# Splitting the gated activations where they are made, and not where they are read, in a float32 decoder layer

## The chip, the cores and the metric

One core of one Trainium2 chip runs the whole layer in one launch. The metric is the device time of one execution, in microseconds (us), as the median over several runs.

## The reference

The change touches the last part of the layer, the gated feed-forward block and the final norm. All values are float32.

```python
def layer_tail(x, o_a, o_b, lp):
    ...
    h = rmsnorm(x, lp['norm2_g'])
    return x + (jax.nn.silu(h @ lp['w_gate']) * (h @ lp['w_up'])) @ lp['w_down']
...
    y_prompt = rmsnorm(xp, final_norm_g)
    y_sample = rmsnorm(xs, final_norm_g)
```

There are 1024 prompt tokens and 8 sample tokens, the model width is 1024, and w_gate, w_up and w_down have 2816 inner columns or rows.

## The kernel before

Every float32 product is made of three TensorE products: each operand is split into a high part, rounded to the type fp32r, and a low part, the rest, and high x high, high x low and low x high are added up. Each large product is also computed by a seven-product scheme on 2 x 2 blocks, so sums of blocks are formed first. Phase one goes through 22 units (a unit is 256 columns of w_gate, even, or w_up, odd); in each, TensorE runs seven roles `i` on two token halves `s`, ScalarE and VectorE take the results out of PSUM, ScalarE rounds the next unit's weights and GpSimd makes their low parts. After each pair of units the seven activation sums are stored to DRAM, unsplit, before the next odd unit may overwrite them. The down phase has 12 passes over six groups of stored activations (two passes for each group, one for each token half); each loads seven blocks, splits them with ScalarE, GpSimd and VectorE, multiplies them with split sums of w_down, and VectorE adds every product in PSUM to an accumulator in SBUF. The order of work on an engine is the order of its program, and semaphores tie the engines together; a transfer queue, that of SyncE, issues in its own program order too.

Of the kernel before, what the change touches and what calls it, by code (L numbers as in the profile page):

```python
# [26 lines left out]
P = 128  # L27
# [4 lines left out]
NB = 8  # L32
# [89 lines left out]
def build_program(nc, A, C, O):  # L122
# [2278 lines left out]
    act_dram = nc.dram_tensor("act_scratch", (NJ, 2, P, 7, 256), F32, kind="Internal").ap()  # L2401
# [17 lines left out]
    c_in, c_in_0 = x_in[0:7], 32  # L2419
    c_high, c_high_0 = k_turned, 2 * NT  # L2420
    c_low_pool, c_low_pool_0 = kT_ready, 2 * NT
    c_low_dve, c_low_dve_0 = v_kept, 2 * NT
# [186 lines left out]

    def store_act(sp, j):  # L2610
        sp.wait_ge(act_sum, act_sum_0 + 4 * j + 4)
        sp.wait_ge(act_done, act_done_0 + 3 * j + 3)
        sp.wait_ge(taken_dve, taken_dve_0 + take_number(2 * j + 1, 6, 1))
# [15 lines left out]
    c_part = [a_part, [[rounded(f"c{i}_{part}", [P, 512], "x_all", c_word[1][i] + 512 * part) for part in range(2)]  # L2629
                       for i in range(7)]]  # L2630
    x1_s, y_s, y_s_low = w_at(3072, [D]), w_at(4160, [D]), w_at(5184, [D])
    sq_y = w_at(41320, [512]).bitcast(BF16)
    FINAL = [0, 1, 4, 5, NT, 2, 3, 6, 7]

    act_s_ready, y_s_done, y_s_moved = sem("act_s_ready"), sem("y_s_done"), sem("y_s_moved")
    y_squared, y_inv, y_normed = sem("y_squared"), sem("y_inv"), sem("y_normed")
    y_stored = [sem("y_stored0"), sem("y_stored1")]
    D_PLAIN = {0: (0, 0), 3: (1, 1), 5: (1, 0), 7: (0, 1)}
    D_SUMS = {1: 1, 2: 2, 4: 3, 6: 5}
# [11 lines left out]
    def d_source(g, i, jj):  # L2651
        return d_block(g, *D_PLAIN[i])[jj] if i in D_PLAIN else w_at(d_word[i][1] + 512 * jj, [512])

    def wait_d_free(eng, g, i):

        if g == 0:
            eng.wait_ge(gu_done, gu_done_0 + gu_number(NU - 1, 4 if i == 7 else i, 1))
        else:
            eng.wait_ge(pass_done, pass_done_0 + 14 * (2 * g - 1) + 2 * (0 if i == 7 else i) + 2)

    def load_d_raw(sp, g, jj):
        if g == 0:
            sp.wait_ge(w_low, w_low_0 + 7 * (NU - 1 + jj))
        else:
            sp.wait_ge(d_low_pool, d_low_pool_0 + 7 * d_ops(g))
            sp.wait_ge(d_low_dve, d_low_dve_0 + d_ops(g))
# [4 lines left out]
    def wait_d_raw(eng, g):  # L2671
        for jj in range(size(g)):
            eng.wait_ge(d_in[jj], d_in_0 + 16 * (g + 1))

    def d_sum_dve(dve, g, i):

        wait_d_raw(dve, g)
        wait_d_free(dve, g, i)
        base = d_sum_base(g)
        for jj in range(size(g)):  # L2680
            own = w_at(d_word[i][1] + 512 * jj, [512])
            b11, b12, b21, b22 = (d_block(g, a, h)[jj] for a in range(2) for h in range(2))
            if i == 1:
                dve.tensor_tensor(own, b12, b11, ALU.subtract).then_inc(d_sum, 1)
            elif i == 2:
                dve.wait_ge(d_sum, d_sum_0 + base + jj + 1)
                dve.tensor_tensor(own, b22, w_at(d_word[1][1] + 512 * jj, [512]), ALU.subtract).then_inc(d_sum, 1)
            elif i == 4:
                dve.tensor_tensor(own, b22, b12, ALU.subtract).then_inc(d_sum, 1)
            else:  # L2690
                dve.tensor_tensor(own, b21, b11, ALU.subtract).then_inc(d_sum, 1)
        if i == 6:
            for jj in range(size(g)):
                own = w_at(d_word[i][1] + 512 * jj, [512])
# [3 lines left out]
    def d_sum_base(g):
        return 5 * sum(size(x) for x in range(g))

    def d_ops(g):
        return sum(size(x) for x in range(g))

    def d_round(act, g, i):
        if i in D_PLAIN:
            wait_d_raw(act, g)
            wait_d_free(act, g, i)
        for jj in range(size(g)):
            if i not in D_PLAIN:
                act.wait_ge(d_sum, d_sum_0 + d_sum_base(g) + (D_SUMS[i] - 1) * size(g) + jj + 1)  # L2710
            act.activation(d_view(g, i, 0, jj), d_source(g, i, jj), ACT.Copy).then_inc(d_high, 1)

    def d_low_part(eng, g, i):
        for jj in range(size(g)):
            eng.wait_ge(d_high, d_high_0 + 8 * d_ops(g) + i * size(g) + jj + 1)
            if i == 1:
                eng.wait_ge(d_sum, d_sum_0 + d_sum_base(g) + size(g) + jj + 1)
            elif i == 4:
                eng.wait_ge(d_sum, d_sum_0 + d_sum_base(g) + 4 * size(g) + jj + 1)
            eng.tensor_tensor(d_view(g, i, 1, jj), d_source(g, i, jj), d_view(g, i, 0, jj).bitcast(F32), ALU.subtract)\  # L2720
               .then_inc(d_low_dve if i == 7 else d_low_pool, 1)

    def load_c(sp, p, i):
# [8 lines left out]
        else:  # L2732
            sp.wait_ge(pass_done, pass_done_0 + 14 * (p - 2) + 2 * i + 2)
        if p:
            sp.wait_ge(c_high, c_high_0 + 7 * (p - 1) + i + 1)
        j = GROUPS[g][0]
        dst = w_at(c_word[s][i] + 512, [size(g), 256])
        sp.dma_start(dst, act_dram[j:j + size(g), s, :, i].rearrange("j p n -> p j n")).then_inc(c_in[i], 16)

    def c_round(act, p, i):  # L2740
        g, s = p // 2, p % 2
        n = 256 * size(g)
        act.wait_ge(c_in[i], c_in_0 + 16 * (p + 1))
        act.activation(c_part[s][i][0][:, 0:n], w_at(c_word[s][i] + 512, [n]), ACT.Copy).then_inc(c_high, 1)

    def c_low(eng, p, i):
        g, s = p // 2, p % 2
        n = 256 * size(g)
        eng.wait_ge(c_high, c_high_0 + 7 * p + i + 1)
        eng.tensor_tensor(c_part[s][i][1][:, 0:n], w_at(c_word[s][i] + 512, [n]), c_part[s][i][0][:, 0:n].bitcast(F32),  # L2750
                          ALU.subtract).then_inc(c_low_pool if i < 4 else c_low_dve, 1)
# [7 lines left out]
    def stage5_sync(sp):  # L2759
# [33 lines left out]
        for k, t in enumerate(FINAL):  # L2793
            sp.wait_ge(y_normed, k + 1)
# [36 lines left out]
    def stage5_tensor(pe):  # L2831
# [8 lines left out]
        for p in range(NPASS):  # L2840
            g, s = p // 2, p % 2
            for i in range(7):
                pe.wait_ge(c_high, c_high_0 + 7 * p + i + 1)
                if i < 4:
                    pe.wait_ge(c_low_pool, c_low_pool_0 + 4 * p + i + 1)
                else:
                    pe.wait_ge(c_low_dve, c_low_dve_0 + 3 * p + i - 3)
                if s == 0:
                    pe.wait_ge(d_high, d_high_0 + 8 * d_ops(g) + (i + 1) * size(g))
                    pe.wait_ge(d_low_pool, d_low_pool_0 + 7 * d_ops(g) + (i + 1) * size(g))  # L2850
                for q in range(2):
                    if i in (2, 3, 4, 6):
                        pe.wait_ge(added, added_0 + 14 * p + 2 * {2: 0, 3: 1, 4: 2, 6: 4}[i] + q + 1)
                    elif p:
                        pe.wait_ge(added, added_0 + 14 * (p - 1) + 2 * {0: (5, 3), 1: (6, 5), 5: (3, 6)}[i][s] + q + 1)
                    else:
                        wait_gu_taken(pe, NU - 1, {0: 5, 1: 6, 5: 3}[i], q)
                    pass_product(pe, p, i, q).then_inc(pass_done, 1)
            if s == 0:
                if g == 0:  # L2860
                    pe.wait_ge(act_s_ready, 2)
                pe.wait_ge(d_high, d_high_0 + 8 * d_ops(g + 1))
                pe.wait_ge(d_low_dve, d_low_dve_0 + d_ops(g + 1))
# [4 lines left out]
    def stage5_scalar(act):  # L2868
# [12 lines left out]
        for u in range(1, NU):  # L2881
            for i in range(7):
# [17 lines left out]
        for p in range(NPASS):  # L2900
            for i in range(7):
                if p + 1 < NPASS:
                    c_round(act, p + 1, i)
                if p % 2 == 1 and p + 1 < NPASS:
                    d_round(act, p // 2 + 1, i)
            if p % 2 == 1 and p + 1 < NPASS:
                d_round(act, p // 2 + 1, 7)
        act.wait_ge(y_s_done, 1)
        act.activation(y_s[0:2 * NB, :], bank[1][0:2 * NB, :], ACT.Copy).then_inc(y_s_done, 1)
        for k, t in enumerate(FINAL):  # L2910
# [169 lines left out]
```

## Time and profile before

| what | value |
|---|---|
| time, median of 3 runs | 1681.5 us (1681.33 to 1681.65) |
| profiled execution, its own time | 1680.37 us |
| its span | 1678.7 us |
| busy: TensorE matmul, VectorE, GpSimd, ScalarE | 91%, 56%, 45%, 39% |
| mean granted TensorE clock | 0.961 |
| chain of waits that ended last | PE 74%, DVE 16%, issue 4%, ACT 4% |
| DVE waited for PE results of the down phase (L2974) | 70.2 us |
| PE waited for DVE adds of the down phase (L2974) | 37.0 us in 10 waits |
| PE weight loads waited for ScalarE roundings of stored blocks (L2744) | 26.5 us in 5 waits, and 3.8 us in 2 |

PE is TensorE, DVE is VectorE, ACT is ScalarE, POOL is GpSimd and SP is SyncE. Busy shares are shares of the span; the waits are from the view of waits for the stretch from 1310 us to the end. The profiler's span starts a little after the execution, so it is compared with the profiled execution's own time, not with the median.

### The profile page before, as it was taken

Reading aid. Unit: us, or ns where it says so; the run is one execution under the profiler, and the core shown is the slowest. Engines: PE = TensorE matmul, PEld = TensorE weight load, DVE = VectorE, ACT = ScalarE, POOL = GpSimd, SP = SyncE. Lnnn points to the kernel's source line nnn. Section 1 sums busy time; section 2 is a strip of 40 time slices with the busy share of each in tenths; the row PEclk is TensorE's granted clock in tenths of the full one; section 3 lists DMA queues with packets and bytes.
Section 4 is the critical chain, followed back from the end, with each engine's and each line's share of the span. In section 5 each row is a group of like instructions: output and inputs, shape, how many; then the busy total and the mean of one; then the engine's idle time right before and its main releaser. Section 6 shows DMA issues by size and latency. Waiting matters only on the chain.

```text
span 1678.7 us, 27370 instructions
## 1 busy us (share of the span) xinstructions
PE 1520.2 (91%) x10221; PEld 1311.9 (78%) x10221; DVE 939.4 (56%) x1568; ACT 649.9 (39%) x1376; POOL 751.9 (45%) x737
## 2 busy tenths in 40 slices
PE   7999999999788999998977999999999969888894
PEld 7989998785476677676755999999999967666672
DVE  5683211333258899984365544444444477678766
ACT  6222222221037666773244333333333342323322
POOL 3472332624135444451164444444444475557643
PEclk9999999999879999999988999999999989999997
DMA  6140215428320000004012133333333374333222
GB/s 207 52 155 29 79 58 108 104 74 212 95 73 4 7 4 4 1 1 175 18 57 89 38 104 107 108 107 106 96 95 95 95 258 138 117 118 125 58 67 102
DMA packets 127340, 148.68 MB, mean 89 GB/s; under 512 B 15408, under 2 KB 110737, under 8 KB 127113
## 3 DMA queue, kind: packets, MB, share of 16 engines
q1 hardware_dynamic: 108842, 127.62, 23.5%
q0 software_dynamic: 4880, 11.91, 2.7%
q10 hardware_dynamic: 13488, 7.41, 1.7%
q8 instruction: 82, 1.34, 0.3%
q14 instruction: 48, 0.39, 0.1%
HBM read 115.22 MB, written 35.75 MB: 90 GB/s over the span
## 4 chain that ended last, share of the span: by engine, by line
PE 74%; DVE 16%; issue 4%; ACT 4%; POOL 1%; DMA 1%; DVEq 0%; POOLq 0%; ACTq 0%
PE bankpair L2486 8%; PE bankpair L2487 7%; PE bankpair L2488 7%; PE bankpair L2811 4%; PE bankpair L392 4%; PE bankpair L1045 4%; PE bankpair L393 4%; PE bankpair L396 4%; PE bankpair L2813 4%; PE bankpair L2812 4%; PE bankpair L1878 3%; PE bankpair L1847 2%; PE bankpair L1963 2%; PE bankpair L1965 2%; PE bankpair L1964 2%
## 5 line engine op out<-in xcount | busy, mean ns | idle before, releaser
L2486 PE MATMUL bankpair<-b,a 128*128 128x256 f32 (+1 forms) x1232 | 350.4, 284 | 13.3 <-ACT wide L2567 10.9
L2487 PE MATMUL bankpair<-b,a 128*128 128x256 f32 (+1 forms) x1232 | 348.0, 282 | 0.0
L2488 PE MATMUL bankpair<-b,a 128*128 128x256 f32 (+1 forms) x1232 | 347.9, 282 | 0.0
L2486 PEld LDWEIGHTS bankpair<-b,a 128*128 128x128 f32 x1232 | 233.1, 189 | 15.8 <-ACT wide L2567 11.3
L2547 POOL TENSOR_TENSOR a<-wide,a 128x512 fp32r<-128x512 f32 x121 | 155.7, 1294 | 191.4 <-ACT a L2541 140.5
L2488 PEld LDWEIGHTS bankpair<-b,a 128*128 128x128 f32 x1232 | 233.6, 190 | 0.0
L2487 PEld LDWEIGHTS bankpair<-b,a 128*128 128x128 f32 x1232 | 233.4, 189 | 0.0
L392 PE MATMUL bankpair<-win_high,h_high 128*128 128x256 f32 (+2 forms) x648 | 188.1, 290 | 0.4 <-POOL win_low L564 0.4
L396 PE MATMUL bankpair<-win_low,h_high 128*128 128x256 f32 (+2 forms) x648 | 181.6, 282 | 0.0
L393 PE MATMUL bankpair<-win_high,h_low 128*128 128x256 f32 (+1 forms) x576 | 163.4, 284 | 0.0
L2144 POOL TENSOR_SCALAR work<-work,gate,small 128x640 f32<-128x640 f32 (+7 forms) x128 | 102.3, 804 | 121.5 <-DVE small L2298 121.1
L2974 DVE TENSOR_TENSOR wide<-wide,bankpair 128x512 f32<-128x512 f32 x168 | 111.2, 681 | 71.4 <-PE bankpair L2813 70.2
L2567 ACT ACTIVATE wide<-bankpair 128x256 f32<-128x256 f32 (+1 forms) x154 | 58.2, 386 | 158.3 <-PE bankpair L2488 113.1
L392 PEld LDWEIGHTS bankpair<-win_high,h_high 128*128 128x128 f32 (+1 forms) x648 | 116.5, 180 | 2.5 <-issue 0.6
L396 PEld LDWEIGHTS bankpair<-win_low,h_high 128*128 128x128 f32 (+1 forms) x648 | 115.2, 179 | 2.0
L393 PEld LDWEIGHTS bankpair<-win_high,h_low 128*128 128x128 f32 x576 | 110.6, 192 | 0.0
L2008 ACT ACTIVATE pT_high<-bankpair 128x512 fp32r<-128x512 f32 (+1 forms) x148 | 86.0, 596 | 62.0 <-PE bankpair L1878 38.5
L2291 DVE TENSOR_TENSOR pT_low<-bankpair,pT_high 128x512 fp32r<-128x512 f32 (+1 forms) x148 | 99.0, 682 | 13.1 <-ACT pT_high L2008 11.2
L2541 ACT ACTIVATE a<-wide 128x512 fp32r<-128x512 f32 x121 | 75.6, 629 | 75.0 <-DVE wide L2532 42.7
L2720 POOL TENSOR_TENSOR b<-wide,b 128x512 fp32r<-128x512 f32 x59 | 86.7, 1486 | 39.4 <-DVE wide L2696 22.8
L2811 PE MATMUL bankpair<-b,a 128*128 128x512 f32 x154 | 67.1, 435 | 40.5 <-DVE wide L2974 35.2
L2000 ACT ACTIVATE work<-bankpair,small 128x640 f32<-128x640 f32 (+7 forms) x128 | 88.9, 699 | 16.6 <-DVE small L2276 10.5
(381 smaller groups left out, 3520.4 us busy)
## 6 DMA issues: line engine op xcount, KB each, us to landing
act_scratch<-wide SPq DMA_DIRECT2D x22, 896.0 KB
wide<-act_scratch SPq DMA_DIRECT2D x70, 256.0 KB, 3.4
w_raw<-in_w_gate SPq DMA_DIRECT2D x11, 1024.0 KB, 6.2
wide<-in_w_up SPq DMA_DIRECT2D x11, 1024.0 KB, 5.3
work<-in_w_in SPq DMA_DIRECT2D x7, 1024.0 KB, 5.7
w_raw<-in_w_down SPq DMA_DIRECT2D x6, 1024.0 KB, 5.0
wide<-in_w_down SPq DMA_DIRECT2D x5, 1024.0 KB, 7.1
work<-in_cache_kv_cmp POOLq DMA_DIRECT2D x32, 128.0 KB, 3.5
```

Of the source, the lines that this page charges most:

```text
L392: pe.matmul(out, h_high[:, k, P * t:P * t + n], win_high[c][:, k, :], start=(k == 0), stop=False)
L393: pe.matmul(out, low[:, k, 0:n], win_high[c][:, k, :], start=False, stop=False)
L396: return pe.matmul(out, h_high[:, k, P * t:P * t + n], win_low[c][:, k, :], start=False, stop=(k == KD - 1))
L2000: ins = act.activation(probs(n, r), score_row(e, r), ACT.Exp, bias=neg_max[:, r:r + 1], accum_out=row_sum[kind][:, r:r + 1])
L2144: pool.tensor_scalar(p, p, gate[:, i, col:col + 1], inv_sum[kind][:, r:r + 1], ALU.mult, ALU.mult)\
L2291: dve.tensor_tensor(pT_low[0:k, n % 3, :], pb(4 + n % 2)[0:k, :], pT_high[0:k, n % 3, :].bitcast(F32), ALU.subtract)\
L2486: pe.matmul(out, wh, bh, start=first, stop=False, skip_group_check=True)
L2487: pe.matmul(out, wh, bl, start=False, stop=False, skip_group_check=True)
L2488: ins = pe.matmul(out, wl, bh, start=False, stop=(k == 3), skip_group_check=True)
L2547: pool.tensor_tensor(as_blocks(a_part[i][1][:, :]), w_source(u, i), as_blocks(a_part[i][0][:, :]).bitcast(F32), ALU.subtract)\
L2811: pe.matmul(out, c_high_of, dh, start=first, stop=False, skip_group_check=True)
L2974: dve.tensor_tensor(x, x, role_bank(p % 2, i)[:, 512 * q:512 * q + 512], ALU.add).then_inc(added, 1)
```

## The change

Three things are changed. (1) In phase one ScalarE rounds each of the seven activation sums into one of four high buffers, GpSimd subtracts it from the sum in place, and the two parts are stored apart; the down phase loads both and splits nothing. (2) In the down phase the sums and low parts of w_down are put one after each add of VectorE, and its low parts are shared out anew. (3) The last pass goes by token tile and then by role, and the final norms are reordered.

```diff
-    act_dram = nc.dram_tensor("act_scratch", (NJ, 2, P, 7, 256), F32, kind="Internal").ap()
+    act_dram = nc.dram_tensor("act_scratch", (NJ, 2, P, 7, 2, 256), F32, kind="Internal").ap()
+    ACT_ORDER = (6, 1, 0, 4, 2, 5, 3)
...
+    def act_round(act, j, n):
...
+        if n < 4 and j:
+            act.wait_ge(high_stored, high_stored_0 + 112 * j)
+        elif n >= 4:
+            act.wait_ge(high_stored, high_stored_0 + 112 * j + 64)
+        if n >= 4:
+            act.wait_ge(act_low, act_low_0 + 7 * j + n - 3)
+        elif j:
+            act.wait_ge(act_low, act_low_0 + 7 * j if n < 3 else 7 * j - 3)
+        act.activation(act_high_of[n % 4][:, :], w_at(516 + 516 * i, [512]), ACT.Copy).then_inc(act_high, 1)
+
+    def act_low_part(dve, j, n):
...
+        dve.wait_ge(act_high, act_high_0 + 7 * j + n + 1)
+        dve.tensor_tensor(own, own, act_high_of[n % 4][:, :].bitcast(F32), ALU.subtract).then_inc(act_low, 1)
+
+    def store_act_high(sp, j, n):
+        sp.wait_ge(act_high, act_high_0 + 7 * j + n + 1)
+        src = act_high_of[n % 4][:, :].bitcast(F32).rearrange("p (s n) -> p s n", s=2)
+        sp.dma_start(act_dram[j, :, :, ACT_ORDER[n], 0].rearrange("s p n -> p s n"), src).then_inc(high_stored, 16)
+
     def store_act(sp, j):
...
+        for n in range(7):
+            store_act_high(sp, j, n)
+        sp.wait_ge(act_low, act_low_0 + 7 * j + 7)
         blocks = w_at(516, [7, 516])
         for s in range(2):
-            sp.dma_start(act_dram[j, s], blocks[:, :, 256 * s:256 * s + 256]).then_inc(act_stored, 16)
+            sp.dma_start(act_dram[j, s, :, :, 1], blocks[:, :, 256 * s:256 * s + 256]).then_inc(act_stored, 16)
...
# load_c: one transfer brings high and low
+        src = act_dram[j:j + size(g), s, :, i].rearrange("j p t n -> p j (t n)")
+        sp.dma_start(dst, src).then_inc(c_in[s][i], 16)
-    def c_round(act, p, i):
-    def c_low(eng, p, i):
...
# TensorE: order of the last pass
+            order = [(i, q) for i in range(7) for q in range(2)] if p < NPASS - 1 else [(i, q) for q in range(2) for i in range(7)]
...
# ScalarE, phase one, after the takes of role i and before the rounding of weights
+                if u % 2 and i >= 5:
+                    for n in (0,) if i == 5 else (1, 2):
+                        act_round(act, u // 2, n)
+                if u % 2 == 0 and i < 4:
+                    act_round(act, u // 2 - 1, i + 3)
...
# GpSimd, phase one
+                if u % 2 and u > 1:
+                    for n in {0: (0, 1), 1: (2,), 2: (3, 4), 3: (5,), 4: (6,)}.get(i, ()):
+                        act_low_part(pool, u // 2 - 1, n)
                 gu_low_part(pool, u, i)
...
# VectorE, down phase: one preparing operation behind each add
+        for p in range(NPASS - 1):
             for i in range(7):
+                for q in range(2):
+                    add(p, i, q)
+                    prepare(p, 2 * i + q)
```

`prepare` runs one of the eight sums of w_down of the next group, or one of VectorE's eight low parts. The queue's order around `store_act(j)` is unchanged: it stands behind the load of the weights of unit 2j + 4, and ScalarE's first take of unit 2j + 3 still waits for all stores of pair j.

## Rows read from the trace of the kernel before

**Rows 1.** Timeline of ScalarE: start us, us, instruction, [idle before, releaser].

```profile
1044.66 0.38 ACT L2567 ACTIVATE wide<-bankpair 128x256 f32<-128x256 f32 x1 [0.50 <-PE bankpair L2488]
...
1058.97 0.38 ACT L2567 ACTIVATE wide<-bankpair 128x256 f32<-128x256 f32 x1
```

**Rows 2.** View of transfers, 1040 to 1110 us, 40 slices of 1.75 us.

```profile
GB/s 0 0 80 326 276 384 385 208 2 0 0 0 0 50 346 212 0 0 0 0 0 0 0 9 0 57 272 276 386 381 280 4 9 0 0 0 15 290 295 0
...
w_raw<-in_w_gate SPq DMA_DIRECT2D x2, 1024.0 KB, 6.3
```

**Rows 3.** Windows: length, PE, PEld, DVE, ACT, POOL busy us (count), clock, DMA share, GB/s.

```profile
960.00:1040.00 80.00, 79.59 (x665) 79.17 (x664) 36.66 (x57) 29.24 (x60) 36.77 (x28) 1.00 0.32 100
...
1420.00:1440.00 20.00, 13.33 (x48) 9.95 (x47) 17.34 (x20) 8.63 (x16) 16.31 (x12) 0.83 0.15 35
...
1500.00:1520.00 20.00, 20.00 (x88) 14.62 (x87) 13.02 (x18) 6.73 (x12) 8.26 (x7) 1.00 0.26 74
...
1660.00:1679.00 19.00, 0.00 (x0) 0.00 (x0) 7.03 (x7) 5.20 (x10) 7.14 (x10) 0.53 0.29 112
```

More of the change, by code:

```diff
@@ L2400, in build_program @@
     x1_dram = nc.dram_tensor("x1_scratch", (XT, P, D), F32, kind="Internal").ap()
-    act_dram = nc.dram_tensor("act_scratch", (NJ, 2, P, 7, 256), F32, kind="Internal").ap()
+    act_dram = nc.dram_tensor("act_scratch", (NJ, 2, P, 7, 2, 256), F32, kind="Internal").ap()
+    ACT_ORDER = (6, 1, 0, 4, 2, 5, 3)
+    act_high_of = [rounded(f"act_high{n}", [P, 512], "x_all", word) for n, word in enumerate((11264, 19272, 25304, 41320))]
     w_raw_in, w_raw_in_0 = [w_in_first[2], x_in[7]], [16, 32]
@@ L2418, in build_program @@
     d_low_dve, d_low_dve_0 = oaT_ready, XT
[L2419 to L2422, printed above, removed]
+    act_high, act_high_0 = k_turned, 2 * NT
+    act_low, act_low_0 = kT_ready, 2 * NT
+    high_stored, high_stored_0 = v_kept, 2 * NT
     acc_in, acc_in_0 = w_in_ready, 64
@@ L2608, in act_sums @@
             dve.tensor_tensor(gu_block(u, "S4"), gu_block(u, (1, 0)), gu_block(u, "S2"), ALU.subtract).then_inc(act_sum, 1)
+    def act_round(act, j, n):
+        i = ACT_ORDER[n]
+        if i in (6, 0):
+            act.wait_ge(act_done, act_done_0 + 3 * j + (2 if i else 3))
+        elif i == 5:
+            act.wait_ge(taken_dve, taken_dve_0 + take_number(2 * j + 1, 6, 1))
+        else:
+            act.wait_ge(act_sum, act_sum_0 + 4 * j + {1: 1, 4: 2, 2: 3, 3: 4}[i])
+        if n < 4 and j:
[8 more added lines that the diff above has]
+    def act_low_part(dve, j, n):
+        own = w_at(516 + 516 * ACT_ORDER[n], [512])
+        if n == 0:
+            dve.wait_ge(act_sum, act_sum_0 + 4 * j + 4)
+            dve.wait_ge(taken_dve, taken_dve_0 + take_number(2 * j + 1, 6, 1))
+        dve.wait_ge(act_high, act_high_0 + 7 * j + n + 1)
[4 more added lines that the diff above has]
+        sp.dma_start(act_dram[j, :, :, ACT_ORDER[n], 0].rearrange("s p n -> p s n"), src).then_inc(high_stored, 16)
     def store_act(sp, j):
-        sp.wait_ge(act_sum, act_sum_0 + 4 * j + 4)
-        sp.wait_ge(act_done, act_done_0 + 3 * j + 3)
-        sp.wait_ge(taken_dve, taken_dve_0 + take_number(2 * j + 1, 6, 1))
+        for n in range(7):
+            store_act_high(sp, j, n)
+        sp.wait_ge(act_low, act_low_0 + 7 * j + 7)
         blocks = w_at(516, [7, 516])
         for s in range(2):
-            sp.dma_start(act_dram[j, s], blocks[:, :, 256 * s:256 * s + 256]).then_inc(act_stored, 16)
+            sp.dma_start(act_dram[j, s, :, :, 1], blocks[:, :, 256 * s:256 * s + 256]).then_inc(act_stored, 16)
         for a, b in ((0, 0), (0, 1)):
@@ L2628, in build_program, with pass_number @@
     c_word = [a_word, [22232, 23256, 9216, 10240, 0, 1024, 2048]]
-    c_part = [a_part, [[rounded(f"c{i}_{part}", [P, 512], "x_all", c_word[1][i] + 512 * part) for part in range(2)]
-                       for i in range(7)]]
+    c_all = [[rounded(f"c{s}_{i}", [P, 1024], "x_all", c_word[s][i]) for i in range(7)] for s in range(2)]
+    d_spare = [w_at(4160 + 512 * jj, [512]) for jj in range(2)]
     x1_s, y_s, y_s_low = w_at(3072, [D]), w_at(4160, [D]), w_at(5184, [D])
     sq_y = w_at(41320, [512]).bitcast(BF16)
-    FINAL = [0, 1, 4, 5, NT, 2, 3, 6, 7]
+    FINAL = [0, 1, 4, 5, NT, 2, 6, 3, 7]
     act_s_ready, y_s_done, y_s_moved = sem("act_s_ready"), sem("y_s_done"), sem("y_s_moved")
-    y_squared, y_inv, y_normed = sem("y_squared"), sem("y_inv"), sem("y_normed")
+    y_squared, y_inv, y_normed, y_normed_pool = sem("y_squared"), sem("y_inv"), sem("y_normed"), sem("y_normed_pool")
+    y_scaled = o_rows_taken
     y_stored = [sem("y_stored0"), sem("y_stored1")]
     D_PLAIN = {0: (0, 0), 3: (1, 1), 5: (1, 0), 7: (0, 1)}
-    D_SUMS = {1: 1, 2: 2, 4: 3, 6: 5}
+    c_in = [x_in[0:7], [hid_summed, hid_ready, pairs_turned, pairs_even, pairs_odd, sorted_even, sorted_odd]]
+    C_BASE = [7 * [32], [10, 10, 36, 18, 18, 18, 18]]
+    SUM_ORDER, DVE_ORDER = (1, 2, 6, 4), (1, 2, 4, 6)
+    ROUND_ORDER = [(0, 1, 2, 3, 4, 5, 6, 7)] + (NG5 - 1) * [(0, 7, 1, 2, 3, 4, 5, 6)]
+    POOL_ORDER = [(0, 3, 5, 7)] + (NG5 - 1) * [(0, 7, 3, 5)]
+    def pass_number(p, i, q):
+        return 14 * p + (7 * q + i if p == NPASS - 1 else 2 * i + q) + 1
     def size(g):
@@ L2651, in d_source @@
     def d_source(g, i, jj):
-        return d_block(g, *D_PLAIN[i])[jj] if i in D_PLAIN else w_at(d_word[i][1] + 512 * jj, [512])
+        if i in D_PLAIN:
+            return d_block(g, *D_PLAIN[i])[jj]
+        return d_spare[jj] if i == 6 else w_at(d_word[i][1] + 512 * jj, [512])
     def wait_d_free(eng, g, i):
@@ L2658, in wait_d_free, with d_ops, d_number, wait_d_ready @@
         else:
-            eng.wait_ge(pass_done, pass_done_0 + 14 * (2 * g - 1) + 2 * (0 if i == 7 else i) + 2)
+            eng.wait_ge(pass_done, pass_done_0 + pass_number(2 * g - 1, 0 if i == 7 else i, 1))
+    def d_ops(g):
+        return sum(size(x) for x in range(g))
+    def d_number(order, g, i, jj):
+        return len(order) * d_ops(g) + order.index(i) * size(g) + jj + 1
+    def wait_d_ready(eng, g, i):
+        eng.wait_ge(d_high, d_high_0 + d_number(ROUND_ORDER[g], g, i, size(g) - 1))
+        if i in POOL_ORDER[g]:
+            eng.wait_ge(d_low_pool, d_low_pool_0 + d_number(POOL_ORDER[g], g, i, size(g) - 1))
+        else:
+            eng.wait_ge(d_low_dve, d_low_dve_0 + d_number(DVE_ORDER, g, i, size(g) - 1))
     def load_d_raw(sp, g, jj):
@@ L2664, in load_d_raw @@
         else:
-            sp.wait_ge(d_low_pool, d_low_pool_0 + 7 * d_ops(g))
-            sp.wait_ge(d_low_dve, d_low_dve_0 + d_ops(g))
+            sp.wait_ge(d_low_pool, d_low_pool_0 + 4 * d_ops(g))
+            sp.wait_ge(d_sum, d_sum_0 + 4 * d_ops(g))
         j = GROUPS[g][jj]
@@ L2698, in d_sum_base @@
[L2698 to L2710, printed above, removed]
-            act.activation(d_view(g, i, 0, jj), d_source(g, i, jj), ACT.Copy).then_inc(d_high, 1)
@@ L2713, in d_low_part, with d_sum_dve @@
[L2713 to L2721, printed above, removed]
+    def d_sum_dve(dve, g, i, jj):
+        own = d_source(g, i, jj)
+        b11, b12, b21, b22 = (d_block(g, a, h)[jj] for a in range(2) for h in range(2))
+        dve.wait_ge(d_in[jj], d_in_0 + 16 * (g + 1))
+        if i == 6:
+            if g:
+                dve.wait_ge(d_low_dve, d_low_dve_0 + 4 * d_ops(g))
+                dve.wait_ge(d_high, d_high_0 + 8 * d_ops(g))
+        else:
+            wait_d_free(dve, g, i)
+        if i in (2, 6):
+            dve.wait_ge(d_sum, d_sum_0 + d_number(SUM_ORDER, g, {2: 1, 6: 2}[i], jj))
+        x, y = {1: (b12, b11), 2: (b22, d_source(g, 1, jj)), 6: (b21, d_source(g, 2, jj)), 4: (b22, b12)}[i]
+        dve.tensor_tensor(own, x, y, ALU.subtract).then_inc(d_sum, 1)
@@ new lines, in d_round, with d_low_part @@
+    def d_round(act, g, i):
+        wait_d_free(act, g, i)
+        for jj in range(size(g)):
+            if i in D_PLAIN:
+                act.wait_ge(d_in[jj], d_in_0 + 16 * (g + 1))
+            else:
+                act.wait_ge(d_sum, d_sum_0 + d_number(SUM_ORDER, g, i, jj))
+            act.activation(d_view(g, i, 0, jj), d_source(g, i, jj), ACT.Copy).then_inc(d_high, 1)
+    def d_low_part(eng, g, i, jj):
+        eng.wait_ge(d_high, d_high_0 + d_number(ROUND_ORDER[g], g, i, jj))
+        if i in (1, 2):
+            eng.wait_ge(d_sum, d_sum_0 + d_number(SUM_ORDER, g, {1: 2, 2: 6}[i], jj))
+        eng.tensor_tensor(d_view(g, i, 1, jj), d_source(g, i, jj), d_view(g, i, 0, jj).bitcast(F32), ALU.subtract)\
+           .then_inc(d_low_pool if i in POOL_ORDER[g] else d_low_dve, 1)
@@ L2793, in stage5_sync @@
         for k, t in enumerate(FINAL):
-            sp.wait_ge(y_normed, k + 1)
+            if k < 2:
+                sp.wait_ge(y_normed_pool, k + 1)
+            else:
+                sp.wait_ge(y_normed, k - 1)
             dst = O["y_prompt"][0, P * t:P * t + P] if t < NT else O["y_sample"][:, 0, :]
@@ L2807, in pass_product @@
         for jj in range(size(g)):
-            c_high_of, c_low_of = (c_part[s][i][part][:, 256 * jj + P * q:256 * jj + P * q + P] for part in range(2))
+            c_high_of, c_low_of = (c_all[s][i][:, 512 * jj + 256 * part + P * q:512 * jj + 256 * part + P * q + P]
+                                   for part in range(2))
             dh, dl = d_view(g, i, 0, jj), d_view(g, i, 1, jj)
@@ L2841, in stage5_tensor @@
             g, s = p // 2, p % 2
[L2842 to L2845, printed above, removed]
-                else:
[L2847 to L2858, printed above, removed]
+            order = [(i, q) for i in range(7) for q in range(2)] if p < NPASS - 1 else [(i, q) for q in range(2) for i in range(7)]
+            for i, q in order:
+                if q == 0:
+                    pe.wait_ge(c_in[s][i], C_BASE[s][i] + 16 * (g + 1))
+                    if s == 0:
+                        wait_d_ready(pe, g, i)
+                if i in (2, 3, 4, 6):
+                    pe.wait_ge(added, added_0 + pass_number(p, {2: 0, 3: 1, 4: 2, 6: 4}[i], q))
+                elif p:
+                    pe.wait_ge(added, added_0 + pass_number(p - 1, {0: (5, 3), 1: (6, 5), 5: (3, 6)}[i][s], q))
+                else:
+                    wait_gu_taken(pe, NU - 1, {0: 5, 1: 6, 5: 3}[i], q)
+                pass_product(pe, p, i, q).then_inc(pass_done, 1)
             if s == 0:
@@ L2861, in stage5_tensor @@
                     pe.wait_ge(act_s_ready, 2)
[L2862 to L2863 removed]
+                wait_d_ready(pe, g, 7)
                 ins = sample_down(pe, g)
@@ L2892, in stage5_scalar @@
                 else:
-                    c_round(act, 0, i - 1)
                     d_round(act, 0, i - 1)
-        c_round(act, 0, 6)
         d_round(act, 0, 6)
         d_round(act, 0, 7)
+        for n in range(3, 7):
+            act_round(act, NJ - 1, n)
         act.wait_ge(act_stored, act_stored_0 + 80 * NJ)
         act.activation(act_s[:, :, 0:NB], act_s_raw.rearrange("p f b n -> p f (b n)"), ACT.Copy).then_inc(act_s_ready, 1)
[L2900 to L2907, printed above, removed]
+        for g in range(1, NG5):
+            for i in ROUND_ORDER[g]:
+                d_round(act, g, i)
         act.wait_ge(y_s_done, 1)
@@ L2918, in stage5_scalar, with final_norm @@
             act.activation(sq_y[0:n, :], final_rows(t), ACT.Square, accum_out=ssf[0:n, t:t + 1]).then_inc(y_squared, 1)
+            if k == 3:
+                for x in range(2):
+                    act.wait_ge(y_inv, x + 1)
+                    act.activation(final_rows(FINAL[x]), final_rows(FINAL[x]), ACT.Copy, scale=rf[:, FINAL[x]:FINAL[x] + 1]).then_inc(y_scaled, 1)
+    def final_norm(eng, k):
+        t = FINAL[k]
+        n = rows(t)
+        eng.wait_ge(norm2_ready, 32)
+        eng.wait_ge(y_inv, k + 1)
+        eng.scalar_tensor_tensor(out=final_rows(t), in0=final_rows(t), scalar=rf[0:n, t:t + 1],
+                                 in1=norm_g[0:n, :], op0=ALU.mult, op1=ALU.mult)\
+           .then_inc(y_normed, 1)
     def stage5_pool(pool, chain):
@@ L2922, in stage5_pool @@
             for i in range(7):
+                if u % 2 and u > 1:
+                    for n in {0: (0, 1), 1: (2,), 2: (3, 4), 3: (5,), 4: (6,)}.get(i, ()):
+                        act_low_part(pool, u // 2 - 1, n)
                 gu_low_part(pool, u, i)
-        for i in range(7):
-            if i < 4:
-                c_low(pool, 0, i)
-            d_low_part(pool, 0, i)
-        for p in range(NPASS):
-            for i in range(7):
-                if i < 4 and p + 1 < NPASS:
-                    c_low(pool, p + 1, i)
-                if p % 2 == 1 and p + 1 < NPASS:
-                    d_low_part(pool, p // 2 + 1, i)
+        for g in range(NG5):
+            for i in POOL_ORDER[g]:
+                for jj in range(size(g)):
+                    d_low_part(pool, g, i, jj)
+            if g == 0:
+                for n in range(7):
+                    act_low_part(pool, NJ - 1, n)
         for k, t in enumerate(FINAL):
@@ L2937, in stage5_pool @@
             inv_rms(pool, chain.link, ssf[0:n, t:t + 1], rf[0:n, t:t + 1], D).then_inc(y_inv, 1)
+            if k == 3:
+                for x in range(2):
+                    pool.wait_ge(y_scaled, 1 + x + 1)
+                    pool.tensor_tensor(final_rows(FINAL[x]), final_rows(FINAL[x]), norm_g[:, :], ALU.mult).then_inc(y_normed_pool, 1)
     def stage5_vector(dve, chain):
@@ L2953, in stage5_vector @@
                     gu_sum_dve(dve, u + 1, i)
-                if u + 1 == NU and i in D_SUMS:
-                    d_sum_dve(dve, 0, i)
-        for i in (4, 5, 6):
-            c_low(dve, 0, i)
+                if u + 1 == NU:
+                    for x in {1: (1,), 2: (2,), 5: (6, 4)}.get(i, ()):
+                        for jj in range(2):
+                            d_sum_dve(dve, 0, x, jj)
+                    for x in {5: (1,), 6: (2,)}.get(i, ()):
+                        for jj in range(2):
+                            d_low_part(dve, 0, x, jj)
         dve.wait_ge(act_s_ready, 1)
@@ L2992, in stage5_vector @@
-        for p in range(NPASS):
-            for i in range(7):
-                add(p, i)
-                if i == 0 and p == 0:
-                    d_low_part(dve, 0, 7)
-                if p % 2 == 1 and p + 1 < NPASS and i in D_SUMS:
-                    d_sum_dve(dve, p // 2 + 1, i)
-                if p + 1 < NPASS and i in (4, 5, 6):
-                    c_low(dve, p + 1, i)
-                if p == NPASS - 1 and i in (1, 2, 3, 4):
-                    final_norm(i - 1)
-                if p == NPASS - 1 and i == 5:
-                    join_sample()
-            if p % 2 == 1 and p + 1 < NPASS:
-                d_low_part(dve, p // 2 + 1, 7)
@@ L3007, in stage5_vector @@
-        for k in range(4, XT):
-            final_norm(k)
+            x = w_at(ACC + D * (4 * s + 2 * b + q), [D])[:, 512 * h:512 * h + 512]
+            dve.wait_ge(pass_done, pass_done_0 + pass_number(p, i, q))
+            if p < 2:
+                dve.wait_ge(acc_in[s], acc_in_0 + 64)
+            if i in (3, 4, 5):
+                dve.wait_ge(added, added_0 + pass_number(p, {3: 2, 4: 1, 5: 0}[i], q))
+            elif p >= 2:
+                dve.wait_ge(added, added_0 + pass_number(p - 2, {0: 5, 1: 4, 2: 3, 6: 6}[i], q))
@@ new lines, in add, with prepare @@
+            dve.tensor_tensor(x, x, role_bank(p % 2, i)[:, 512 * q:512 * q + 512], ALU.add).then_inc(added, 1)
+        def prepare(p, at):
+            if p % 2 and p + 1 < NPASS:
+                g, n = p // 2 + 1, at - 3
+            else:
+                g, n = p // 2, at + 11
+            if n < 0 or n >= 16 or p % 2 and p + 1 == NPASS or p == 0 and n < 12:
+                return
+            jj = n % 2
+            if jj < size(g):
+                if n < 8:
+                    d_sum_dve(dve, g, SUM_ORDER[n // 2], jj)
+                else:
+                    d_low_part(dve, g, DVE_ORDER[(n - 8) // 2], jj)
@@ new lines, in stage5_vector @@
+        for p in range(NPASS - 1):
+            for i in range(7):
+                for q in range(2):
+                    add(p, i, q)
+                    prepare(p, 2 * i + q)
+        for q in range(2):
+            for i in range(7):
+                add(NPASS - 1, i, q)
+                if q == 0 and i == 3:
+                    dve.wait_ge(acc_in[0], acc_in_0 + 80)
+                    dve.wait_ge(y_s_done, 2)
+                    dve.tensor_tensor(x1_s[0:NB, :], x1_s[0:NB, :], y_s[0:NB, :], ALU.add).then_inc(act_sum, 1)
+                elif q == 0 and i == 5:
+                    dve.wait_ge(act_sum, act_sum_0 + 4 * NJ + 1)
+                    dve.wait_ge(y_s_moved, 16)
+                    dve.tensor_tensor(x1_s[0:NB, :], x1_s[0:NB, :], y_s_low[0:NB, :], ALU.add).then_inc(act_sum, 1)
+                elif q == 1 and i in (0, 2, 4):
+                    final_norm(dve, 2 + i // 2)
@@ L3010, in build_program @@
+        for k in range(5, XT):
+            final_norm(dve, k)
     block = ctx.enter_context(nc.Block())
```

66 lines of the change are left out of this document (4 added, 62 removed).

## Prediction

> Two stages count. In phase one TensorE is the limit: 79.59 us busy of 80, 665 matmuls, so a unit of 168 takes about 20.2 us, and nothing lost there comes back [rows 3]. In the down phase it is not: 88 matmuls fit in 20 us at full clock, but only 48 ran in 1420 to 1440, at clock 0.83 [rows 3]. At 88 per 20 us the phase's 1012 matmuls need 230 us of the roughly 293 it takes. Taking 84 roundings and 84 low parts away and spreading the rest should give back about 45 us, and the last pass by tile shortens a tail that runs 19 us and more without TensorE by about 10: 55 us saved.
>
> Phase one pays. ScalarE's fifth rounding of a pair must wait until four highs are stored, and their stores queue behind a 1 MB weight load. Before, the transfers began near 1043.5 and the first 2 MB were moved near 1051 [rows 2]; with landing I put the release at 52 to 53. Meanwhile ScalarE does not take role 2, before at 1044.66 [rows 1], which TensorE needs near 1049: a stall of about 5 us. From there roundings and GpSimd lows (1.31 us each, 36.77 / 28 [rows 3]) alternate, so the seventh low ends near 1066, its 1.8 MB of stores near 1072, and ScalarE's first take of the odd unit, before at 1058.97 [rows 1], waits for them: another 5 us. That is 9 to 10 us in each of nine pairs, 86 us, and some 20 us for the clock falling after such gaps, as it stood at 0.83 beside gaps before [rows 3]. Sum: 1681.5 + 106 - 55, rounded to 1730 us.
>
> The strongest way to the other side: the high stores land early enough for TensorE and the lows' stores cost only about 3 us in each pair, 27 us in all, and the down phase gives its full 55: 1653 us.
>
> I predict 1730 us, 1692 to 1762, with chances of 0.15 faster, 0.03 within 0.2% and 0.82 slower.

## The result, and the profile after

With the change the kernel takes 1763.15 us (median of four runs, 1762.65 to 1763.73), against 1681.41 us for the kernel before, timed beside it: a ratio of 1.0488, 95% interval 1.047 to 1.0506. It is slower by 82 us. The forecast was slower too, at 1730 us, and its range ended at 1762.

Two stretches answer for it. A stage begins here with the first product of its line on TensorE. The view of one line's instructions gives these times for the changed kernel; the columns are shortest, median and longest duration in ns, then the starts of the first and last.

```profile
L2487 PE MATMUL bankpair<-b,a x1232: 276/283/583, 902.6 to 1476.9; 128*128 128x256 f32 x88, 128*128 128x260 f32 x88
...
L2841 PE MATMUL bankpair<-b,c x308: 387/396/767, 1477.3 to 1743.9; 128*128 128x512 f32 x154
```

And for the kernel before:

```profile
L2486 PE MATMUL bankpair<-b,a x1232: 276/282/580, 902.3 to 1362.9; 128*128 128x256 f32 x88, 128*128 128x260 f32 x88
...
L2811 PE MATMUL bankpair<-b,a x154: 387/396/767, 1364.5 to 1641.3; 128*128 128x512 f32 x154
```

| us | before | after | difference |
|---|---|---|---|
| ahead of phase one | 902.3 | 902.6 | +0.3 |
| phase one | 462.2 | 574.7 | +112.5 |
| down phase and tail, to the end of the span | 314.2 | 283.6 | -30.6 |
| span | 1678.7 | 1760.9 | +82.2 |

The windows answer to [rows 3]: length, busy us of PE, PEld, DVE, ACT, POOL with counts, clock, share and GB/s of the transfers. The changed kernel:

```profile
960.00:1040.00 80.00, 67.34 (x508) 66.72 (x507) 26.02 (x39) 27.19 (x57) 46.67 (x35) 0.89 0.38 119
...
1440.00:1460.00 20.00, 16.64 (x140) 16.44 (x138) 6.60 (x9) 6.54 (x13) 14.59 (x11) 0.98 0.43 131
1460.00:1480.00 20.00, 19.81 (x132) 19.16 (x132) 12.53 (x19) 7.16 (x16) 7.70 (x5) 0.85 0.97 365
1480.00:1500.00 20.00, 4.80 (x13) 3.31 (x12) 6.83 (x9) 7.75 (x14) 14.65 (x11) 0.67 0.65 234
1500.00:1520.00 20.00, 13.11 (x50) 10.63 (x51) 9.95 (x17) 0.35 (x1) 0.00 (x0) 0.74 1.02 358
1520.00:1540.00 20.00, 20.00 (x88) 14.63 (x87) 12.07 (x17) 5.71 (x10) 5.89 (x5) 1.00 0.85 286
...
1680.00:1700.00 20.00, 20.00 (x88) 14.66 (x87) 10.02 (x17) 0.09 (x1) 0.00 (x0) 1.00 0.36 114
```

Phase one runs 508 matmuls in 80 us where 665 ran, and the clock is 0.89, not 1.00. The down phase, once under way, holds 88 matmuls (once 87) in every 20 us from 1520 to 1700 without the gaps that [rows 3] had at 1420: this part of the change works. Which of its edits gives how much of that, no run separates. Between the two lies a deeper hole than before, 13 and 50 matmuls in the two stretches from 1480 to 1520; the kernel before had 53 and 65 from 1360 to 1400.

The view of waits names what phase one waits for after the change, from 930 to 1430 us: the total in us, times, longest.

```profile
ACT act_high L2628 <- DMA act_scratch<-act_high: 92.4, 18, 9.1
...
PE bankpair L2487 <- ACT wide L2568: 77.1, 18, 5.3
ACT wide L2568 <- DMA wide<-wide: 67.8, 9, 8.6
```

There are two kinds of wait of ScalarE on a store, and 18 stalls of TensorE on ScalarE's takes (a take copies a result out of PSUM): two for each of nine pairs of units. One pair on ScalarE's timeline, which answers to [rows 1]:

```profile
1045.54 0.66 ACT L2568 ACTIVATE wide<-bankpair 128x256 f32<-128x256 f32 x2 [8.56 <-DMA wide<-wide]
...
1065.27 0.62 ACT L2628 ACTIVATE act_high<-wide 128x512 fp32r<-128x512 f32 x1
...
1067.85 0.39 ACT L2568 ACTIVATE wide<-bankpair 128x260 f32<-128x260 f32 x1 [1.05 <-PE bankpair L2489]
1076.78 0.63 ACT L2628 ACTIVATE act_high<-wide 128x512 fp32r<-128x512 f32 x1 [8.54 <-DMA act_scratch<-act_high]
1077.32 0.61 ACT L2542 ACTIVATE a<-wide 128x512 fp32r<-128x512 f32 x1
1077.84 0.64 ACT L2568 ACTIVATE wide<-bankpair 128x256 f32<-128x256 f32 x2
...
1097.80 0.66 ACT L2568 ACTIVATE wide<-bankpair 128x256 f32<-128x256 f32 x2 [6.73 <-DMA wide<-wide]
```

The take that waited 8.56 us at 1045.54 comes again at 1097.80, so this pair takes 52.3 us, and the nine take 53.0 on average; before a pair took 40.6. After the take at 1067.85 ScalarE stands for 8.5 us before its fifth rounding, and only behind that comes the take of role 2 at 1077.84 that TensorE needs. The transfers of the same stretch, 40 slices of 1.75 us from 1040 to 1110, answer to [rows 2]:

```profile
GB/s 346 268 15 0 0 133 383 84 0 0 0 9 0 0 0 0 48 290 304 383 173 32 183 94 150 0 0 0 0 211 342 348 152 0 9 177 382 41 0 0
```

From slice 17 (1068.0) to slice 21 (1076.75) the rates add up to (48 + 290 + 304 + 383 + 173) x 1.75 / 1000 = 2.1 MB, the 1 MB weight load and the four high stores behind it; ScalarE goes on where they end. SyncE's own timeline shows that the queue also stood before them: start us, us, instruction.

```profile
1067.80 0.38 SPq L2511 DMA_DIRECT2D w_raw<-in_w_gate  x1
1068.22 13.88 SPq L2642 DMA_DIRECT2D act_scratch<-act_high  x7
```

The load was issued at 1067.80, when GpSimd had freed its buffer, and the first high store only behind it, though the fourth rounding was done at 1065.9. So from the fourth rounding's end to the release at 1076.78 some 2.3 us were the queue standing at the load, and 8.6 us the issues and transfers behind it. The lows, 1.8 MB, go out from 1090.75 to 1097.75, and there the next take is released.

### The profile page after: what moved, and what is told of

Same layout as the page of the kernel before. It is cut to its first block, busy times and chain, and to the rows that moved or that the text cites. A ratio compares the mean times of both kernels' runs of the same rounds, so it can differ in the third digit from the quotient of the medians.

```text
span 1760.9 us, 27466 instructions
## 1 busy us (share of the span) xinstructions
PE 1548.3 (88%) x10221; PEld 1342.5 (76%) x10221; DVE 904.7 (51%) x1552; ACT 646.4 (37%) x1371; POOL 750.7 (43%) x735
## 4 chain that ended last, share of the span: by engine, by line
PE 60%; POOL 11%; DVE 11%; issue 8%; ACT 4%; SPq 3%; DMA 3%; POOLq 0%; ACTq 0%; DVEq 0%
POOL wide L2637 5%; POOL a L2548 5%; PE bankpair L2841 4%; PE bankpair L2843 4%; PE bankpair L2842 4%; PE bankpair L1045 4%; PE bankpair L392 4%; PE bankpair L393 3%; PE bankpair L396 3%; PE bankpair L2487 3%; PE bankpair L2489 3%; PE bankpair L2488 3%; PE bankpair L1878 3%; DMA wide<-wide 2%; PE bankpair L1847 2%
## 5 line engine op out<-in xcount | busy, mean ns | idle before, releaser
L2487 PE MATMUL bankpair<-b,a 128*128 128x256 f32 (+1 forms) x1232 | 368.6, 299 | 90.1 <-ACT wide L2568 90.1
L2488 PE MATMUL bankpair<-b,a 128*128 128x256 f32 (+1 forms) x1232 | 363.7, 295 | 0.0
L2489 PE MATMUL bankpair<-b,a 128*128 128x256 f32 (+1 forms) x1232 | 363.3, 295 | 0.0
L2487 PEld LDWEIGHTS bankpair<-b,a 128*128 128x128 f32 x1232 | 250.6, 203 | 94.2 <-ACT wide L2568 94.2
L2488 PEld LDWEIGHTS bankpair<-b,a 128*128 128x128 f32 x1232 | 250.8, 204 | 0.0
L2489 PEld LDWEIGHTS bankpair<-b,a 128*128 128x128 f32 x1232 | 249.8, 203 | 0.0
L2841 PE MATMUL bankpair<-b,c 128*128 128x512 f32 x308 | 123.7, 402 | 27.3 <-DVE wide L3018 24.9
L2843 PE MATMUL bankpair<-b,c 128*128 128x512 f32 x308 | 122.5, 398 | 0.0
L2842 PE MATMUL bankpair<-b,c 128*128 128x512 f32 x308 | 122.4, 397 | 0.0
L2581 DVE TENSOR_TENSOR wide<-wide,bankpair 128x256 f32<-128x256 f32 (+1 forms) x132 | 53.6, 420 | 131.7 <-ACT wide L2568 66.1
L2760 POOL TENSOR_TENSOR b<-w_raw,b 128x512 fp32r<-128x512 f32 x24 | 32.9, 1374 | 178.2 <-ACT b L2754 178.2
```

The costliest lines, as they stand in the source:

```text
L2487: pe.matmul(out, wh, bh, start=first, stop=False, skip_group_check=True)
L2488: pe.matmul(out, wh, bl, start=False, stop=False, skip_group_check=True)
L2489: ins = pe.matmul(out, wl, bh, start=False, stop=(k == 3), skip_group_check=True)
L2841: pe.matmul(out, c_high_of, dh, start=first, stop=False, skip_group_check=True)
L2842: pe.matmul(out, c_high_of, dl, start=False, stop=False, skip_group_check=True)
L2843: ins = pe.matmul(out, c_low_of, dh, start=False, stop=(jj == size(g) - 1), skip_group_check=True)
```

## The experiments

All are changes to the changed kernel. The stage lengths are read as above.

| kernel | time, us | phase one, us | down phase to end, us |
|---|---|---|---|
| before | 1681.4 | 462.2 | 314.2 |
| after | 1763.15 | 574.7 | 283.6 |
| no split, unsplit blocks stored twice | 1639.54 | 458.9 | 276.4 |
| the same with the work, untied | 1638.54 | 454.0 | 277.4 |
| high stores ahead of the weight load | 1705.13 | 515.2 | 284.4 |
| sample low part behind the first pass | 1754.18 | 573.5 | 273.3 |
| no lows | 1707.47 | 523.3 | 280.0 |
| no lows, high stores ahead | 1639.73 | 454.0 | 280.5 |

### No split, the same bytes

```diff
     def act_round(act, j, n):
+        return
...
     def act_low_part(dve, j, n):
+        return
...
+        for part in range(2):
+            for s in range(2):
+                sp.dma_start(act_dram[j, s, :, :, part], blocks[:, :, 256 * s:256 * s + 256]).then_inc(act_stored, 16)
```

> The changed kernel without the split of the activation sums: no rounding and no low part of them is computed, and each unsplit block is stored twice, into the place of the high and of the low part, so that the bytes stored and loaded stay the same. Theory A (the loss is the waits that tie ScalarE's program to the stores and to GpSimd's lows): phase one goes back to the 40.6 us of a pair that it had, and the kernel takes about 1640 us. Rival B (the loss is the doubled traffic to DRAM): the pairs stay near 52 us and the kernel stays above 1740 us. Rival C (the loss is the added work of ScalarE and GpSimd): as A here, told apart by the next run.

Measured: 1639.54 us in one run. Phase one is back at its old length (458.9 us, 462.2 before), though the transfers moved 189.0 MB, as after the change (189.1 MB; before it 148.7 MB). Traffic is not the cause.

### The same work of ScalarE and GpSimd, without the ties

```diff
     def act_round(act, j, n):
...
+        act.activation(act_high_of[n % 2][:, :], w_at(516 + 516 * i, [512]), ACT.Copy).then_inc(act_high, 1)
...
     def act_low_part(pool, j, n):
...
+        pool.tensor_tensor(act_high_of[2 + n % 2][:, :], norm_g[:, 0:512], norm_g[:, 512:1024], ALU.subtract).then_inc(act_low, 1)
```

> As the run before, but ScalarE also makes the 77 roundings, at their places and with the waits for their data, into two buffers that nothing reads, and GpSimd makes 77 subtractions of the same size at their places, on other data. The stores wait for neither. The work is that of the changed kernel; the waits for stores and for lows are gone. Theory A: within 5 us of the run before, about 1643 us. Rival C (added work, and VectorE slowed by GpSimd beside it): most of the loss comes back, above 1720 us.

Measured: 1638.54 us in one run, 1 us from the run before. In the last pair the loads of the second pass also wait for the roundings here. Windows of this run:

```profile
960.00:1040.00 80.00, 80.00 (x673) 80.00 (x672) 40.65 (x59) 37.59 (x76) 56.27 (x43) 1.00 0.45 146
```

Windows of the run without the work:

```profile
960.00:1040.00 80.00, 79.50 (x665) 79.08 (x663) 36.84 (x57) 29.00 (x60) 36.81 (x28) 1.00 0.45 146
```

With the work GpSimd is busy 56.3 us of 80 in place of 36.8, ScalarE 37.6 in place of 29.0 and VectorE 40.7 in place of 36.8 for two operations more, and TensorE runs 673 matmuls in place of 665. The added work costs no time, and of the causes named above only the waits are left.

### The high stores ahead of the weight load

```diff
         for u in range(2, NU):
-            load_w_raw(sp, u)
-            if u % 2 == 0 and u >= 4:
-                store_act(sp, u // 2 - 2)
+            if u % 2 == 0 and u >= 4:
+                for n in range(4):
+                    store_act_high(sp, u // 2 - 2, n)
+            load_w_raw(sp, u)
+            if u % 2 == 0 and u >= 4:
+                store_act(sp, u // 2 - 2, 4)
```

> The changed kernel with one change of order in the transfer queue: the first four high stores of a pair are issued ahead of the 1 MB load of the weights of unit 2j + 4 and not behind it. Theory A with the weight load as the cause of the late stores: ScalarE's wait of 8.5 us before the fifth rounding falls to 1 to 3 us, the lows end and are stored some 6 us earlier, and nine pairs give back 50 to 75 us: about 1700 us. Rival D (the alternation of roundings and lows alone sets the second wait, whatever the first does): TensorE's first stall goes, the second grows by as much, and the kernel stays above 1745 us.

Measured: 1705.13 us, ratio to before 1.0142 (1.0125 to 1.0159). An order of four stores and one load is worth 58 us. Its waits, 930 to 1430 us:

```profile
ACT wide L2568 <- DMA wide<-wide: 76.9, 10, 8.7
...
PE bankpair L2487 <- ACT wide L2568: 38.9, 11, 4.9
ACT act_high L2628 <- DMA act_scratch<-act_high: 15.0, 9, 1.7
```

The wait before a rounding falls from 92.4 us to 15.0, and TensorE's stalls from 18 to 11. The wait of the take stays. Rival D falls: the second stall did not grow into the room of the first. The high stores of one pair landed 2.8 us after issue (median, 1045 to 1075 us), and 6.3 us in the changed kernel (1050 to 1090 us). The new order takes away both what stood ahead of them, the 1 MB of the load and the queue's wait for its buffer, and does not part the two.

### The sample's low part behind the first pass

```diff
-        dve.wait_ge(act_s_ready, 1)
-        dve.tensor_tensor(act_s[:, :, NB:2 * NB], act_s_raw.rearrange("p f b n -> p f (b n)"), act_s[:, :, 0:NB].bitcast(F32),
-                          ALU.subtract).then_inc(act_s_ready, 1)
...
+            if p == 0:
+                dve.wait_ge(act_s_ready, 1)
+                dve.tensor_tensor(act_s[:, :, NB:2 * NB], act_s_raw.rearrange("p f b n -> p f (b n)"), act_s[:, :, 0:NB].bitcast(F32),
+                                  ALU.subtract).then_inc(act_s_ready, 1)
```

> The changed kernel with one VectorE operation moved: the low part of the sample activations, which waits until every store of the last pair has landed, stands behind the adds of the first pass of the down phase and not ahead of them. Theory E (this wait holds all adds, and so TensorE, for 19.8 us at the start of the down phase): the gap goes, about 1746 us. Rival F (the transfers are full there, share 0.97 and 1.02 in two stretches of 20 us, and hold the second pass anyway): the gap moves behind the first pass, and the kernel stays above 1757 us.

Measured: 1754.18 us, ratio to before 1.0439 (1.0422 to 1.0457), 9 us less than after. It lies between both expectations. TensorE's timeline, the instructions with a wait ahead of them:

```profile
1483.91 0.47 PE L2841 MATMUL bankpair<-b,c 128*128 128x512 f32 x1 [2.58 <-DVE wide L2586]
1489.04 0.77 PE L2841 MATMUL bankpair<-b,c 128*128 128x512 f32 x1 [2.11 <-DVE wide L3014]
1509.79 0.61 PE L2855 MATMUL bankpair<-b,act_s 128*16 128x512 f32 x1 [5.13 <-DVE act_s L3038]
```

In the changed kernel the same view has one gap of 19.76 us before 1506.89:

```profile
1482.55 0.47 PE L2841 MATMUL bankpair<-b,c 128*128 128x512 f32 x1 [2.33 <-DVE wide L2586]
1506.89 0.77 PE L2841 MATMUL bankpair<-b,c 128*128 128x512 f32 x1 [19.76 <-DVE wide L3018]
```

The gap is gone, but the sample's products behind the first pass still wait for the same stores, 5.1 us, and the loads of the second pass stand behind those stores too. So about half of the gap's 19.8 us was the place of this operation. The other half is put down to the lateness of the last pair's stores; no run moves these stores alone.

### No lows, and both together

```diff
     def act_low_part(dve, j, n):
+        return
...
-        sp.wait_ge(act_low, act_low_0 + 7 * j + 7)
+        sp.wait_ge(act_high, act_high_0 + 7 * j + 7)
...
-        if n >= 4:
-            act.wait_ge(act_low, act_low_0 + 7 * j + n - 3)
-        elif j:
-            act.wait_ge(act_low, act_low_0 + 7 * j if n < 3 else 7 * j - 3)
```

> The changed kernel without GpSimd's low parts of the activation sums: they are not computed, the unsplit block is stored in their place as soon as the seventh rounding is done, and no rounding waits for a low part. Roundings, high stores, their four buffers and the order of the transfers stay. Theory A (two waits in each pair: the fifth rounding behind the high stores, and the next odd unit's first take behind the alternation with the lows): the first wait stays, the second nearly goes, a pair takes 46 to 47 us in place of 52.3, and the kernel takes about 1710 us. Rival D (the first wait is the whole cause and the second only follows from it): the second wait stays and the kernel stays above 1745 us.

Measured: 1707.47 us, ratio 1.0158 (1.0141 to 1.0175). Its waits, 930 to 1430 us:

```profile
ACT act_high L2624 <- DMA act_scratch<-act_high: 78.0, 9, 9.0
...
PE bankpair L2487 <- ACT wide L2568: 43.7, 9, 5.2
```

Nine waits for the high stores and nine stalls are left, one in each pair, and no wait of a take for a store. With the high stores ahead of the weight load besides:

> As the run before, with the four high stores ahead of the weight load besides. Theory A: both waits are gone, a pair takes 41 us again, and the kernel comes within 12 us of the one without any split (1639.5 us): 1640 to 1652 us. If a third cause is left in phase one, it stays above 1665 us.

Measured: 1639.73 us, ratio 0.9755 (0.9739 to 0.9772), at the length of the kernel without any split. Its window of phase one:

```profile
960.00:1040.00 80.00, 80.00 (x672) 80.00 (x672) 37.43 (x58) 37.52 (x76) 35.81 (x29) 1.00 0.45 145
```

The two waits are the whole loss of phase one. In the kernel's time one taken away gives 58 us, the other 56 us, both 123 us; in phase one alone both give 120.7 us, 8.2 more than the change had cost there, and where these come from stays open.

## Why the prediction was right in direction and short in size

**The stalls of phase one: right.** It said that TensorE, the limit of phase one, would stall twice in each of nine pairs of units, once because ScalarE must wait for four high stores behind a 1 MB weight load before it may take the result of role 2 out of PSUM, once because the next odd unit's first take (its first copy out of PSUM) waits until the lows, made in turns with the roundings, are stored. This is the main cause of the slowdown, and the runs isolate it. TensorE waits for ScalarE, and ScalarE for stores: phase one grew from 462.2 to 574.7 us, by 112.5 us, where 106 was forecast. With the high stores put ahead of the weight load the kernel took 1705.1 us, without the lows 1707.5 us, with both 1639.7 us, against 1763.15 us. With the same roundings and subtractions tied to no store it took 1638.5 us in one run, so the work itself is free. The forecast's time for the first release held as well: it put it about 12 us after ScalarE's first take of the even unit, and by the trace it came 12.2 us after it (1064.61 to 1076.78).

**Its parts were not split rightly.** It put 86 us down to idle time and 20 us to the clock. TensorE's 18 stalls are 77.1 us by the trace: the nine first ones 4.9 us each, where about 5 was forecast, the nine second ones 3.7, where 5 was forecast. The clock takes more than was forecast. TensorE's timeline after the first gap of a pair: start us, duration, instruction, [idle before, releaser].

```profile
1078.25 0.58 PE L2487 MATMUL bankpair<-b,a 128*128 128x256 f32 x1 [4.73 <-ACT wide L2568]
...
1079.06 0.41 PE L2487 MATMUL bankpair<-b,a 128*128 128x256 f32 x1
1079.27 0.41 PE L2488 MATMUL bankpair<-b,a 128*128 128x256 f32 x1
...
1083.58 0.41 PE L2487 MATMUL bankpair<-b,a 128*128 128x256 f32 x1
```

They start 0.21 us apart until 1083.8 where 0.12 us is usual: this is the lower clock, 1.2 GHz, and about 26 matmuls at it lose 26 x 0.095 = 2.5 us. After the second gap (1041.0 to 1046.0) some 16 matmuls lose 1.5 us. Counted in this way from the timeline after all 18 gaps, some 335 matmuls lose 34 us; with 77.1 us idle that is 111 of the 112.5 us. So the idle time was put 9 us too high and the clock 14 us too low, and that their sum came out close is in part luck. The Trainium skill, "TensorE: Matmul & The Clock Gate", section "Wait — 56ns, not 53.3ns?", has matmuls start N / 1.2 GHz apart on a cold array, one at the lower clock; by it 256 columns give an estimate of 213 ns, and the trace agrees with 0.21 us.

**The down phase: the step that failed.** With the 84 roundings and 84 low parts of stored blocks taken away and the rest spread, it was to give back 45 us in its passes, and 10 us in the tail. It gave back 30.6 us in all. In the tail, from the end of the last add to the end of the span, 21.7 us became 15.2 us, 6.4 us less. The last adds in the chain of waits, start us and us, before and after the change:

```profile
1655.85 1.20 DVE wide L2974 x2
...
1745.00 0.68 DVE wide L3018
```

In the passes 24.2 us were gained, not 45. The forecast counted what the passes no longer do, and overlooked what now stands in front of them: the roundings, lows and stores of the last pair, and behind these VectorE's low part of the sample activations, in program order ahead of the first add. VectorE's timeline after the change:

```profile
1483.46 3.47 DVE L2760 TENSOR_TENSOR b<-wide,b 128x512 fp32r<-128x512 f32 x2
1505.81 0.34 DVE L3004 TENSOR_TENSOR act_s<-wide,act_s 128x176 fp32r<-128x176 f32 x1 [18.87 <-ACT act_s L2929]
1506.07 1.28 DVE L3018 TENSOR_TENSOR wide<-wide,bankpair 128x512 f32<-128x512 f32 x2
```

VectorE stands 18.87 us, and TensorE 19.76 us, since PSUM is not emptied. The chain of waits shows what was ahead of it: start us, us, what.

```profile
1486.35 2.93 POOL b L2760 x2
1489.28 8.55 POOL wide L2637 x7
...
1499.15 1.45 SPq L2652
1500.64 1.40 SPq L2652
1502.09 3.31 DMA wide<-wide
1505.42 0.36 ACT act_s L2929
```

GpSimd's low parts of w_down, then the seven lows of the last pair, then their stores. The hole is not wholly new, though before the change VectorE was busy there, with 5.1 us of splits from 1375.36, and did not stand. TensorE's first product behind it, before the change and in the kernel that leaves the split out and stores each block twice:

```profile
1382.52 0.77 PE L2811 MATMUL bankpair<-b,a 128*128 128x512 f32 x1 [8.56 <-DVE wide L2974]
...
1383.96 0.76 PE L2815 MATMUL bankpair<-b,c 128*128 128x512 f32 x1 [12.47 <-DVE wide L2992]
```

Counted from the first product of the down phase these came after 18.0 and 22.6 us, and after the change after 29.6. So some 11 us of the hole are due to the change, and about 7 of them to the split and its stores. With this one operation of VectorE moved behind the first pass the kernel took 1754.2 us and the down phase 273.3 us. That is 40.9 us less than before the change, still about 14 short of the 55: 3.6 us in the tail and 10.5 in the passes. The forecast took 230 us for the passes' products at full pace and left 18 us for waits; with the operation moved the passes still took 28 us more than 230. Their first 40 us held 118 products where 176 fit at full pace, an estimated loss of 13 us. So nearly half of the 28 us lie at the start of the phase, where the kernel before had run 108 products and so hardly fewer; which wait sets the pace there stays open.

**The strongest way to the other side did not come.** It had the high stores land in time for TensorE and the second wait cost 3 us in a pair, for 1653 us. With the high stores put ahead of the load TensorE no longer waited for them, and still the kernel took 1705.1 us: the second stall was 3.6 to 4.9 us and the clock fell after it, so phase one stayed 53 us longer than before, not 27, and the down phase gave 29.8 us, not 55. Without either wait its terms would give 1681.5 - 55 = 1626.5 us, and 1639.7 was measured.

**The sum.** 112.5 - 30.6 = 81.9 us, beside 106 - 55 = 51 us (48.6 us after the forecast's rounding to 1730). Of the 33 us between result and forecast, 24.4 are the down phase, 6.5 phase one, and 2.4 the rounding of the forecast.

The order of the queue is the root of the first wait. The Trainium skill, "DMA: Bandwidth & Descriptors", section "Queues, rings and completion order", says that on each engine the descriptors of a ring are consumed in order. The trace agrees: the 256 KB high stores of that stretch landed 6.3 us after issue (median) behind the weight load, which itself took 6.2 us, and 2.8 us after issue when they stood ahead of it; turning the order round saved 58 us. The issues keep the program's order too: the load waited for GpSimd to free its buffer, and the first high store, rounded by 1059.2, was issued behind it at 1068.22.

## What to carry to other kernels

- Work moved to engines with idle time is free only if nothing on the limiting engine's path waits for its result. Here 77 roundings and 77 subtractions cost nothing, and the waits that tied them to a ring of four buffers and to a store cost 123 us.
- An engine that empties PSUM should have no wait for a transfer in its program ahead of that. If it must, read what stands ahead of the transfer in its queue: a small store behind a 1 MB load is issued no earlier than the load, which may itself wait for its buffer, and here landed behind it.
- When work leaves a loop, look for the place where its last instalment lands. Here it met the start of the next stage, whose first add stood behind a small operation that waited for all of it.

## What the runs showed of the hardware

Twice an idle time of 4.7 us of TensorE, in the middle of a stage at full clock, was followed by 3.6 us (at 1046.0) or 5.5 us (at 1078.3) at 1.2 GHz, so such a gap cost a third to a half more than its own length. The extra cost did not grow with the gap: after 17 of the 18 gaps it was 1.3 to 2.8 us, 2.8 us after one of 2.87 us and 1.4 us after one of 5.12 us; after the last, of 3.15 us, the matmuls went on 0.12 us apart. The granted clock was 0.89 over the 80 us from 960 in which three of them lie.

VectorE and GpSimd slowed each other: at the end of phase one VectorE's subtraction of 128x512 from SBUF took 0.69 us alone, and 1.7 us (3.47 us for two) while GpSimd subtracted; GpSimd's took 1.25 to 1.29 us alone and 1.75 us then. The timeline of GpSimd after the change, beside VectorE's row at 1483.46 above, and one row of VectorE alone:

```profile
1483.17 1.51 POOL L2760 TENSOR_TENSOR b<-w_raw,b 128x512 fp32r<-128x512 f32 x1 [8.07 <-ACT b L2754]
1484.64 1.75 POOL L2760 TENSOR_TENSOR b<-wide,b 128x512 fp32r<-128x512 f32 x1
...
1488.02 1.25 POOL L2760 TENSOR_TENSOR b<-wide,b 128x512 fp32r<-128x512 f32 x1
...
1507.26 0.69 DVE L2760 TENSOR_TENSOR b<-wide,b 128x512 fp32r<-128x512 f32 x1
```

The Trainium skill, "SBUF — State Buffer", section "Who interferes with whom", says that GpSimd and a VectorE operation of this kind contend for a shared pair of ports, under an exclusive lock. The trace agrees that both lose when they meet, and the runs add that in phase one it did not matter: VectorE had half its time idle, and the kernel with all of GpSimd's extra subtractions took 1638.5 us against 1639.5 us without.
